# Hybrid decoder layer on eight cores: the low parts of the feed-forward weights all made by VectorE instead of partly by GpSimd

## The edit

VectorE makes every low part. The low part of W n (n from 4 to 21) is now made in step n - 4 of VectorE's list, behind the convolution of that step and the low part of D; the low parts of D 17 to 21 follow the same line as those of D 0 to 16. TensorE and the DMA queue wait for VectorE's semaphores instead of GpSimd's. GpSimd has no instruction in the loop.

```diff
@@ which semaphore frees a slot of the ring
             elif kind == "W":
-                eng.wait_ge(s["wb_lo_first"] if n < GROUP else s["wb_lo_ready"], n + 1 if n < GROUP else n + 1 - GROUP)
-            elif kind == "D" and n >= POOL_DOWN:
-                eng.wait_ge(s["w_lo_last"], n - POOL_DOWN + 1)
+                eng.wait_ge(s["wb_lo_ready"], n + 1)
...
@@ GpSimd
-            for n in range(GROUP, WB_UNITS):
-                pool.wait_ge(s["wb_hi_ready"], n + 1)
-                nc.gpsimd.tensor_tensor(wb_lo[:, n % 2, :], slot(("W", n)), wb_hi[:, n % 2, :].bitcast(F32),
-                                        ALU.subtract).then_inc(s["wb_lo_ready"], 1)
-
-            for i in range(POOL_DOWN, FT):
-                n = SPLIT[("D", i)]
-                pool.wait_ge(s["w_hi"], n + 1)
-                hi, lo = parts(("D", i))
-                nc.gpsimd.tensor_tensor(lo, slot(("D", i)), hi.bitcast(F32), ALU.subtract).then_inc(s["w_lo_last"], 1)
...
@@ TensorE, up_b(n)
-                pe.wait_ge(s["wb_lo_first"] if n < GROUP else s["wb_lo_ready"], n + 1 if n < GROUP else n + 1 - GROUP)
+                pe.wait_ge(s["wb_lo_ready"], n + 1)
...
@@ TensorE, down(i)
-                if i < POOL_DOWN:
-                    pe.wait_ge(s["w_lo"], n + 1)
-                else:
-                    pe.wait_ge(s["w_lo_last"], i - POOL_DOWN + 1)
+                pe.wait_ge(s["w_lo"], n + 1)
...
@@ VectorE, up_low(n)
                 nc.vector.tensor_tensor(wb_lo[:, n % 2, :], slot(("W", n)), wb_hi[:, n % 2, :].bitcast(F32),
-                                        ALU.subtract).then_inc(s["wb_lo_first"], 1)
+                                        ALU.subtract).then_inc(s["wb_lo_ready"], 1)
...
@@ VectorE, the loop over the 22 tiles, behind the convolution
-                if i < POOL_DOWN:
+                if i < FT:
                     split_low(("D", i))
+                if GROUP <= i + WB_LEAD - 1 < WB_UNITS:
+                    up_low(i + WB_LEAD - 1)
                 n = gate_tile(i - 1)
```

More of the change, by code:

```diff
@@ L58 @@
 WB_UNITS = D * F // (P * UNIT)
-POOL_DOWN = FT - 5
 WARM = 8
@@ L256, in trunk_kernel @@
         names = """first_v first_x first_hi first_lo vecs_in masks_in sink_in p_in gain_in setup lb_step lb_exp masks_ready
-            x_kept squared sq_step u_hi u_lo w_hi w_lo w_lo_last early_down_in gate_w_in gate_w_hi gate_w_lo split_used whole_used
+            x_kept squared sq_step u_hi u_lo w_hi w_lo early_down_in gate_w_in gate_w_hi gate_w_lo split_used whole_used
             v_done v_out_act v_out_dve summed rstd_step rstd_in diag_ready spread rstd_ready
@@ L266, in trunk_kernel @@
             p_hi p_lo embed_out h1_ready u2_ready sq2_ready sq2_step h1_summed mean2 rstd2 diag2 spread2 R2_ready
-            a_ready conv_step conv_sig g_ready u2_hi_ready u2_lo_ready wb_hi_ready wb_lo_first wb_lo_ready wb_used
+            a_ready conv_step conv_sig g_ready u2_hi_ready u2_lo_ready wb_hi_ready wb_lo_ready wb_used
             b_out b_turned g_hi_ready g_lo_ready down_done
```

## The computation

```python
D_MODEL, SEQ, D_FF, CONV_W = 1024, 1024, 2816, 3

def conv_ffn(u, w_up, conv_w, conv_b, w_down):
    """Gated MLP: down( silu(causal_dwconv3(up_a u)) * up_b u )."""
    h = u @ w_up
    a, b = h[..., :D_FF], h[..., D_FF:]
    a = lax.conv_general_dilated(
        a, conv_w[:, None, :], window_strides=(1,), padding=[(CONV_W - 1, 0)],
        dimension_numbers=('NWC', 'WIO', 'NWC'), feature_group_count=D_FF) + conv_b
    return (jax.nn.silu(a) * b) @ w_down

# in reference(), for the one layer i:
    u = rmsnorm(h, g_mix[i])
    proj = u @ w_in[i]
    ...
    y_hg = hgrn2_mixer(hq, hf, hi, hg, lb_all[i], hg_norm_g[i])
    y_at = swa_sink_attention(aq, ak, av, attn_sinks[i])
    h = h + jnp.concatenate([y_hg, y_at], axis=-1) @ w_out[i]
    h = h + conv_ffn(rmsnorm(h, g_ffn[i]), w_up[i], conv_w[i], conv_b[i], w_down[i])
    gate = jax.nn.sigmoid(rmsnorm(h, g_ple[i]) @ w_ple_gate[i])
    h = h + gate * (p[i] @ w_ple_up[i])
    return rmsnorm(h, g_final)
```

## The kernel as it stood

| | before |
|---|---|
| time, median of 3 runs | 350.97 us (350.62 to 351.51) |
| span of the profiled execution, slowest core | 346.4 us |
| spans of the 8 cores | 341.7 to 346.4 us |
| PE (TensorE matmul) busy | 312.8 us, 90% |
| DVE (VectorE) busy | 222.1 us, 64% |
| ACT (ScalarE) busy | 143.0 us, 41% |
| POOL (GpSimd) busy | 137.6 us, 40% |
| DMA, mean rate | 178 GB/s |

### Its profile

How to read it: one execution, slowest core, us unless ns; L and a number is a source line. 1 busy time by engine, 2 the same in 40 slices (tenths; PEclk the granted TensorE clock), 3 DMA queues, 4 the chain that set the end, 5 groups by cost and what they waited for, 6 DMA issues and landing times.

```text
span 346.4 us, 4888 instructions; the slowest of 8 cores (341.7 to 346.4 us)
## 1 busy us (share of the span) xinstructions
PE 312.8 (90%) x1853; PEld 265.7 (77%) x1853; DVE 222.1 (64%) x368; ACT 143.0 (41%) x254; POOL 137.6 (40%) x108
## 2 busy tenths in 40 slices
PE   5899999899999999999999899889798897966892
PEld 5688889678888998698999798677687675943692
DVE  1694865936536363767123458889888898888533
ACT  4865423104302324082315454565564736333332
POOL 2499905965225140210103134353535344654100
PEclk9999999899999999999899999999999999995698
DMA  7999671040000175753799999639968899200001
GB/s 156 323 331 311 230 251 67 0 123 1 1 2 0 44 222 184 235 182 96 217 274 293 338 348 324 232 112 292 344 249 304 233 326 288 108 0 1 0 2 61
DMA packets 17895, 61.53 MB, mean 178 GB/s; under 512 B 2256, under 2 KB 3024, under 8 KB 17872
## 3 DMA queue, kind: packets, MB, share of 16 engines
q1 hardware_dynamic: 17296, 60.31, 54.0%
q10 hardware_dynamic: 576, 0.91, 1.3%
HBM read 60.69 MB, written 0.52 MB: 177 GB/s over the span
## 4 chain that ended last, share of the span: by engine, by line
PE 54%; DVE 24%; ACT 8%; DMA 5%; issue 5%; POOL 1%; SPq 0%; POOLq 0%; ACTq 0%; DVEq 0%
PE B L853 7%; DVE g_lo L1538 6%; DVE conv L1534 5%; PE B L789 4%; PE B L791 4%; PE B L790 4%; PE B L764 4%; PE B L765 4%; PE B L766 4%; DMA ring<-w_W_in 3%; ACT wb_hi L652 3%; DVE gt_lo L1552 3%; DMA ring<-w_V_in 2%; DVE conv L1542 2%; ACT gt_hi L669 2%
## 5 line engine op out<-in xcount | busy, mean ns | idle before, releaser
L488 POOL TENSOR_TENSOR wb_lo<-ring,wb_hi 128x1024 fp32r<-128x1024 f32 x18 | 42.9, 2384 | 62.1 <-ACT wb_hi L652 62.1
L1078 PEld LDWEIGHTS B<-u,ring 128*128 128x128 f32 x352 | 42.0, 190 | 7.1 <-DVE a_s L1532 5.2
L1078 PE MATMUL B<-u,ring 128*128 128x130 f32 x352 | 43.7, 276 | 4.0 <-DVE a_s L1532 3.3
L1202 DVE TENSOR_TENSOR sp_lo<-ring,sp_hi 128x1024 fp32r<-128x1024 f32 x24 | 32.2, 1354 | 0.0
L519 ACT ACTIVATE sp_hi<-ring 128x1024 fp32r<-128x1024 f32 x27 | 28.1, 1047 | 7.9 <-PE B L791 5.4
L789 PE MATMUL B<-uh,sp_hi 128*128 128x512 f32 (+1 forms) x80 | 31.0, 387 | 0.0
L790 PE MATMUL B<-ul,sp_hi 128*128 128x512 f32 (+1 forms) x80 | 30.3, 379 | 0.0
L791 PE MATMUL B<-uh,sp_lo 128*128 128x512 f32 (+1 forms) x80 | 30.3, 378 | 0.0
L1538 DVE TENSOR_TENSOR g_lo<-silu,g_hi 128x128 fp32r<-128x128 f32 x22 | 23.3, 1057 | 10.4 <-ACT g_hi L692 10.3
L698 ACT ACTIVATE sgm<-conv 128x128 f32<-128x128 f32 x22 | 6.8, 311 | 52.3 <-DVE conv L1545 52.3
L652 ACT ACTIVATE wb_hi<-ring 128x1024 fp32r<-128x1024 f32 x22 | 23.1, 1049 | 7.4 <-PE B L1101 5.7
(11 more groups left out here) (284 smaller groups left out, 730.2 us busy)
## 6 DMA issues: line engine op xcount, KB each, us to landing
ring<-w_U_in SPq DMA_DIRECT2D x22, 512.0 KB, 6.2
ring<-w_W_in SPq DMA_DIRECT2D x22, 512.0 KB, 5.9
ring<-w_D_in SPq DMA_DIRECT2D x18, 512.0 KB, 6.4
ring<-w_O_in SPq DMA_DIRECT2D x8, 512.0 KB, 5.1
gt_raw<-w_T_in SPq DMA_DIRECT2D x8, 512.0 KB, 8.2
ring<-w_x_in SPq DMA_DIRECT2D x7, 512.0 KB, 12.3
ring<-w_Z_in SPq DMA_DIRECT2D x4, 512.0 KB, 11.8
ring<-w_Q_in SPq DMA_DIRECT2D x4, 512.0 KB, 5.3
```

The source lines that it names most:

```text
L488: nc.gpsimd.tensor_tensor(wb_lo[:, n % 2, :], slot(("W", n)), wb_hi[:, n % 2, :].bitcast(F32), ALU.subtract).then_inc(s["wb_lo_ready"], 1)
L1078: mm = nc.tensor.matmul(B[A_BANK[i % 3]][:, 0:OH], slot(unit)[:, P * k:P * k + P], u2[:, k, :], start=(k == 0), stop=(k == KT - 1))
```

## Expected

VectorE was taken to set the loop's pace, with TensorE holding part back. Gains of 7 us over 17 steps, 1.5 and 3 us, less 1 us at the start, sum to 10.5 us: 340.5 us, range 336 to 347.

## Timing with the edit

Change in run time: -6.1%.

| | before | after |
|---|---|---|
| time, median of 4 runs | 350.8 us (348.46 to 351.51) | 330.12 us (328.34 to 339.71) |
| ratio to before, 95% interval | | 0.9393 (0.9346 to 0.9441) |
| span of the profiled execution, slowest core | 346.4 us | 328.5 us |
| median span of the 8 cores | 344.65 us | 325.25 us |

The kernel became 20.7 us faster by the medians, 6.1% by the ratio. The forecast was 340.5 us with a range of 336 to 347, so the direction was right and the gain is twice the one forecast, outside the range.

What follows compares the result with a forecast made beforehand.

Steps and rivals of the forecast that it cites:

- The main cause: Loop: a 128x128 VectorE operation stands still while a GpSimd subtract runs; each subtract already costs VectorE 1.15 or 1.39 us.
- That a low part adds nearly no net time to VectorE: Middle steps: per two steps VectorE loses 2.54 us, gains 2.44 us and drops 1.18 us idle; 11.0 us becomes 9.8.
- That TensorE holds a middle step back: Middle steps: TensorE needs 10.0 us per two steps and holds part back; 0.4 us gained each over 17 steps, 7 us.
- That the start of the loop loses 1 us: Start of the loop: 1 us lost.
- That each of the last four steps gains 0.8 us: Last four steps: 2.06 us off g_lo's 2.34 us against 1.22 us of new work; about 0.8 us each, 3 us.
- The step that held two GpSimd subtracts: The loop step with two GpSimd subtracts: gains about 1.5 us.
- The strongest way to the other side: Every step: TensorE waits for low parts of W about 1.7 us later; adds about 0.5 us a step, near 355 us; held unlikely.

## Afterwards

### Why the prediction had the cause right and the gain half its size

**The main cause.** While GpSimd made a low part (2.37 us for 128x1024), VectorE's next operation on SBUF tiles stood still until GpSimd's ended. The page counts that as VectorE's busy time. Giving all 23 low parts to VectorE adds some 26 us of busy time and takes off about 32 us of standing still, read from the three operations that stood; the busy time fell from 222.1 to 214.3 us. With an unread GpSimd subtract of the same size put back into the changed kernel, which nothing waits for, the time rose from 330.12 to 356.56 us and the stalls were back (a `silu` of 0.28 us took 1.13 in the mean, 1.98 where it stood). With one of half the size it was 337.42 us, and with a GpSimd memset 329.42 us. So the gain is not that TensorE gets the low parts sooner, and it is not GpSimd's load as such: it is that VectorE no longer stands still beside GpSimd's subtracts, which read SBUF while VectorE's next operation wants to. That reading is what makes the difference is argued, not shown: a memset reads nothing, but it computes nothing either, and no run parts the two.

The Trainium skill, "SBUF — State Buffer", section "Who interferes with whom", states that a VectorE instruction with two SBUF inputs contends with a GpSimd instruction that reads SBUF and not with one that only writes it. The runs agree: `silu` took 1.13 us in the mean with the unread subtracts, and 0.29 us inside a memset. The same section states that VectorE instructions with at most one SBUF input, outside its two-port modes, do not contend; the operations with a PSUM operand kept their 0.28 and 0.29 us in every trace here. It also names `tensor_scalar` among those that can enter such a mode, and the first step of the convolution, with a single tensor input, did stand still, beside a subtract (1.74 us in place of 0.35) and beside a memset (1.05 us); no row shows whether it ran in such a mode.

**That a low part adds nearly no net time to VectorE: right.** For two middle steps the forecast took off stalls of 2.54 us and an idle time of 1.18 us, and added 2.44 us, for which it wrote 9.8 us (its terms give 9.7). Two steps of the changed kernel take 9.73.

**That TensorE holds a middle step back: wrong, and the largest miss.** The forecast took from one window that TensorE was busy for 9.06 of 10 us, so needed 10.0 us for two steps, cut that once more for TensorE's later place behind VectorE, and counted 0.4 us a step. Over the 14 middle steps of the kernel before, TensorE was busy as follows (window of exactly these steps; the second row is the same stretch of the kernel after).

```profile
219.45:297.20 77.75, 67.47 (x408) 57.13 (x407) 68.01 (x121) 43.47 (x68) 33.08 (x14) 1.00 0.81 265
```

```profile
219.90:288.02 68.12, 67.35 (x415) 59.03 (x413) 66.33 (x134) 43.76 (x69) 0.00 (x0) 1.00 0.90 300
```

67.47 us over 14 steps is 4.82 a step, 9.64 for two, under VectorE's 9.73, and even that was more than TensorE needs: with GpSimd's subtracts cut to 8 columns and VectorE's list as before, it ran without a gap at 4.65 us a step. So the 0.6 us for two steps that the forecast took back for TensorE were not lost, the step gained 0.69 us and not 0.4, and the 14 steps gave 9.6 us. Against the kernel with 8 columns, a low part on VectorE costs a middle step 0.22 us.

**That the start of the loop loses 1 us: wrong sign.** The first three steps gained 2.25 us; with its 0.4 us a step the forecast had 0.2 for them. It looked at TensorE's later first low part only (that wait came, once, and was 1.0 us), and not at the first operations that stood still there. Timeline of VectorE in the kernel before, in steps 1 and 2:

```profile
209.61 2.48 DVE L1534 TENSOR_SCALAR conv<-a_s,vecs 128x128 f32<-128x128 f32 x1
...
215.41 2.34 DVE L1538 TENSOR_TENSOR g_lo<-silu,g_hi 128x128 fp32r<-128x128 f32 x1 [0.23 <-ACT g_hi L692]
```

**That each of the last four steps gains 0.8 us: mis-sized.** The four gave 5.4 us, 0.88 in the first of them and 1.5 in each of the others. The forecast set the whole 1.22 us of the new low part against 2.06 us of stall. But the step of before also had VectorE wait for ScalarE's sigmoid. Timelines of VectorE, before and after:

```profile
317.31 0.35 DVE L1545 SCALAR_TENSOR_TENSOR conv<-a_s,vecs,conv 128x128 f32<-128x128 f32 x1
318.03 0.29 DVE L1556 TENSOR_TENSOR silu<-conv,sgm 128x128 f32<-128x128 f32 x1 [0.38 <-ACT sgm L698]
```

```profile
301.40 0.35 DVE L1527 SCALAR_TENSOR_TENSOR conv<-a_s,vecs,conv 128x128 f32<-128x128 f32 x1
301.67 1.22 DVE L1184 TENSOR_TENSOR wb_lo<-ring,wb_hi 128x1024 fp32r<-128x1024 f32 x1
302.81 0.28 DVE L1540 TENSOR_TENSOR silu<-conv,sgm 128x128 f32<-128x128 f32 x1
```

From the last convolution step to `silu` it was 0.72 us and is 1.41, so the low part costs 0.69 us and not 1.22; the sigmoid now runs under it. Together with the 2.06 us and more that `g_lo` no longer stands, that makes some 1.4 of the 1.5 us. With only the low parts of D 17 to 21 on VectorE, steps 19 to 21 took 3.10 us each as in the full change, from 4.60. The step that held two GpSimd subtracts gave 2.13 us where 1.5 were forecast.

**What lies behind the loop: not in the sum.** It fell from 23.80 to 22.60 us without an edit. In the long last steps of before TensorE idled between products (the first row below, the second is the kernel after; us in total, times, longest) and its granted clock fell to 0.50, the lower of its two levels (third row).

```profile
PE B L1129 <- DVE g_lo L1538: 5.7, 4, 1.9
```

```profile
PE B L1111 <- DVE g_lo L1520: 3.4, 3, 1.5
```

```profile
315.00:320.00 5.00, 3.05 (x7) 1.82 (x6) 4.52 (x8) 1.46 (x3) 2.84 (x2) 0.50 0.00 0
```

The cores of the kernel before show what this costs. These are the first 5 us behind the start of the last `silu`, on core 0, which needed 22.7 us from there to the end, and on core 1, which needed 24.3:

```profile
322.58:327.58 5.00, 4.20 (x20) 2.61 (x19) 2.60 (x9) 2.60 (x10) 0.00 (x0) 1.00 0.00 0
```

```profile
319.34:324.34 5.00, 5.00 (x14) 3.86 (x14) 1.26 (x5) 0.97 (x3) 0.00 (x0) 0.50 0.00 0
```

After, the clock is 1.00 there on every core, and the part takes 22.6 to 22.75 us. With the last steps alone shortened it was 1.00 on every core too and the part took 22.78 us; with all but the last steps changed it was 0.60 to 0.78 on seven cores, for 23.61 us in the median, and 1.00 on the eighth, for 22.61. Inside the loop the lower clock cost nothing: steps 19 to 21 of the kernel before took 13.8 us on every core, with a mean clock from 0.64 to 0.84. What makes the clock fall stays open: TensorE was busy for only 2.96 of 5 us in the last steps of the kernel after too, and the clock stayed.

**The strongest way to the other side, TensorE waiting in every step for a later low part: it did not happen.** From 222 to 290 us of the kernel after, TensorE's waits for these low parts were:

```profile
PE B L1084 <- DVE wb_lo L1471: 0.6, 2, 0.3
```

0.6 us in all: the lag was paid at the start, as the forecast held likely. DMA rose from 265 to 300 GB/s over the middle steps, and no wait for a transfer stands among the waits of that stretch.

**The sum.** Forecast: 7 for the first 17 steps, less 1 at their start, 1.5 for the step with two subtracts, 3 for the last four: 10.5 us. Measured: 2.25 + 9.6 for the first 17 steps, 2.1, 5.4, and 1.2 behind the loop: 20.6 us. Of the 10 us that the forecast fell short, 4.0 lie in the 14 middle steps, 2.4 in the last four, 2.0 in the first three, 1.2 behind the loop and 0.6 in the step with two subtracts.

### What to carry to other kernels

Before giving GpSimd a part of VectorE's elementwise work, compare the same VectorE operation beside a GpSimd instruction and away from one: if its duration grows there, the page's busy share hides the price, and taking the work back can be free, as here where VectorE's middle steps even became shorter. Size the engine that would bind next over a whole number of steps, not from one window, and do not take a second discount off it without a row that shows one. When an operation is moved into a waiting engine, price it by the time between its neighbours' starts, since it also fills the waits that stood there.

### What the runs showed of the hardware

- Either engine can be the one that stands, by the order of start, and its record becomes longer. In the changed kernel with a GpSimd subtract of 128x1024 added to each step, whose result nobody reads, one that began at 249.86 us, inside a VectorE subtract that had begun at 249.73, was recorded with 2.84 us, where others that began beside short operations took 1.91; the VectorE `silu` behind it was recorded with 1.98 in place of 0.28.
- What a VectorE operation waits for differs by its form. Beside a GpSimd memset of 128x1024, 0.95 us, a `tensor_tensor` of two SBUF tiles (`silu`) kept its 0.29 us and a `tensor_scalar` took 1.05 us in place of 0.35; beside a GpSimd subtract both stood still, and operations with a PSUM operand beside neither. In the time of the kernel 23 such memsets could not be seen (329.42 us), while 23 GpSimd subtracts of 128x512, 1.40 us each, cost 8 us more on the same chip (337.42 us).
- A lowered clock can cost nothing where it falls and something behind it. In the kernel before, TensorE idled in the last steps and its granted clock fell to 0.50; these steps took 13.8 us on every core at a mean clock from 0.64 to 0.84, but the part behind them took 24.3 us on a core whose clock was 0.50 in its first 5 us and 22.7 on one whose clock was 1.00.
